# New places for the third weight pair of the down product, and the last quad's convolution ahead of the first sums

## The diff under test

It gives w2 (the place of pairs 2, 5, 8) a place that held units and halves of the gate product instead of one that held the cached rows, results and sums of the last quads; units 2 and 3, the rests, x0, x1 and the small tiles move too. On SP the first loads (w0, unit 0, x_rest) go ahead of store(41), and the other loads are put in the order in which their new places come free. On ACT gelu(43) ends `gate_up`, and in the first turn of `down` unit_high(2) goes ahead of the splits of w1's sums. On DVE unit_low(0,1) goes from between conv(42) and multiply(42) to behind take_c22(43), conv(43) and multiply(43) go ahead of the first sums, unit_low(2,0) from behind s(1,3) to behind s(1,4), and weight_sum(2) waits for `kept_rows(1)` (quad 43 stored, its sums made) in place of `blocks`. That wait for landed sums moves to SP, ahead of r2. At the end of the kernel invert(7) and finish(6) go ahead of gain_half(1), and the roots of the last rows are interleaved with the scalings.

```diff
-W_LO, W_HI = (49152, 194400, 94208), (161632, 77824, 12288)
-U_LO, U_HI = (65536, 120288, 143872, 127456), (113120, 4096, 151040, 40960)
-X_AT = (32768, 135680, 178016, 186208)
+W_LO, W_HI = (49152, 194400, 32768), (161632, 77824, 16384)
+U_LO, U_HI = (65536, 120288, 96672, 135680), (113120, 8192, 151040, 143872)
+X_AT = (0, 127456, 178016, 186208)
...
         def down_head():
+            sp.wait_ge(half.unit_split, 7 * NF)
+            sp.wait_ge(half.plus_step, 4 * NF)
+            for k in range(2):
+                Done.blocks(sp, k, 1 - k)
+            Done.blocks(sp, 0, 0)
+            tiles.load_w(sp, 0)
             half.made_wait(sp, last - 1, 1)
             tiles.load_unit(sp, 0)
...
+        def down_second():
+            half.made_wait(sp, last, 0)
             tiles.load_unit(sp, 1)
             tiles.load_rest(sp, 0)
...
             half.made_wait(sp, last, 1)
             tiles.load_w(sp, 1)
             half.made_wait(sp, last - 1, 6)
             load_x(2)
+            half.made_wait(sp, last, 2)
+            tiles.load_unit(sp, 2)
             load_x(3)
...
+        def down_third():
+            half.made_wait(sp, last, 6)
+            load_x(0)
+            tiles.load_w(sp, 2)
+            tiles.load_unit(sp, 3)
             sp.wait_ge(tails_done, 2 * NF)
             sp.dma_start(o["conv"], tails[:, :, :]).then_inc(tails_out, 16)
+            store(last)
+            tiles.load_rest(sp, 1)
+            Done.conv_rows(sp)
+            load_x(1)
             store_sums(last - 1)
-            store(last)
...
+            if t == QUADS - 2:
+                down_head()
             if t:
                 store(t - 1)
...
-        Done.gelu_last = staticmethod(lambda: gelu(QUADS - 1))
+        gelu(QUADS - 1)
...
             elif t == QUADS - 1:
+                tiles.unit_low(dve, 0, 1)
                 half.made_wait(dve, t, 1)
...
-            elif t == QUADS - 2:
-                tiles.unit_low(dve, 0, 1)
             multiply(t)
         Done.taken(dve)
         tiles.weight_sum(dve, 1, 2)
-        Done.conv_last = staticmethod(lambda: conv(QUADS - 1))
-        Done.multiply_last = staticmethod(lambda: multiply(QUADS - 1))
+        conv(QUADS - 1)
+        multiply(QUADS - 1)
...
-        done.all_rows(sp)
-        done.made(sp, QUADS - 1, 6)
-        tiles.load_w(sp, 2)
+        tiles.load_unit(sp, 4)
+        done.store_last()
+        for p in range(2):
+            done.blocks(sp, PAIRS - 1, p)
         tiles.load_rest(sp, 2)
-        done.conv_rows(sp)
-        for n in units_at(2):
-            tiles.load_unit(sp, n)
-        done.store_last()
...
-        between = {("s", 0, 3): [(tiles.unit_low, dve, 1, 0)], ("s", 1, 3): [(tiles.unit_low, dve, 2, 0)],
-                   ("s", 1, 4): [(done.conv_last,)], ("s", 2, 3): [(done.multiply_last,)],
+        between = {("s", 0, 3): [(tiles.unit_low, dve, 1, 0)], ("s", 0, 4): [(tiles.unit_low, dve, 2, 0)],
...
                 elif n == 1 and k == 1:
-                    for p in range(2):
-                        done.blocks(dve, PAIRS - 1, p)
+                    done.kept_rows(dve, 1)
+                    done.made(dve, QUADS - 1, 6)
                     for step in range(3):
                         tiles.weight_sum(dve, 2, step)
...
+        invert(7)
+        finish(6)
         gain_half(1)
-        invert(7)
```

More of the change, by code:

```diff
@@ L184 @@
 REST = 4
-W_LO, W_HI = (49152, 194400, 94208), (161632, 77824, 12288)
-U_LO, U_HI = (65536, 120288, 143872, 127456), (113120, 4096, 151040, 40960)
-R_LO, R_HI = (11264, 29696, 31744, 1024), (76800, 28672, 30720, 0)
-X_AT = (32768, 135680, 178016, 186208)
+W_LO, W_HI = (49152, 194400, 32768), (161632, 77824, 16384)
+U_LO, U_HI = (65536, 120288, 96672, 135680), (113120, 8192, 151040, 143872)
+R_LO, R_HI = (15360, 95232, 109984, 112032), (76800, 94208, 108960, 111008)
+X_AT = (0, 127456, 178016, 186208)
 def placed_memory(nc, prefix, items):
@@ L210, in down_memory @@
     items += [(X_AT[q], f"x{q}", [P, 4, 512], F32) for q in range(4)] + [(72704, "x_rest", [P, 2, 512], F32)]
-    items += [(2048, "gain0", [P, 512], F32), (110592, "gain1", [P, 512], F32)]
-    items += [(134624, "ss", [P, 16], F32), (134688, "inv", [P, 16], F32), (134752, "rstd", [P, 16], F32)]
+    items += [(104864, "gain0", [P, 512], F32), (106912, "gain1", [P, 512], F32)]
+    items += [(142848, "ss", [P, 16], F32), (142912, "inv", [P, 16], F32), (142976, "rstd", [P, 16], F32)]
     return placed_memory(nc, prefix, items)
@@ L2294, in kept_rows @@
             eng.wait_ge(sums_done, NF - 1 + p)
-        def all_rows(eng):
-            eng.wait_ge(a_ready, 2 * QUADS)
         def taken(eng):
@@ L2350, in down_head @@
               .then_inc(half.x_loaded[REST], 16)
-            half.made_wait(sp, last - 1, 2)
+        def down_second():
+            half.made_wait(sp, last, 0)
             tiles.load_unit(sp, 1)
-            half.made_wait(sp, last, 0)
             tiles.load_rest(sp, 0)
-            load_x(0)
-            tiles.load_rest(sp, 1)
             half.made_wait(sp, last, 1)
@@ L2385, in _ @@
             if t == QUADS - 2:
[L2386 to L2393, removed]
+                down_second()
+        down_third()
         Done.store_last = staticmethod(lambda: store_sums(QUADS - 1))
@@ L3000, in _ @@
                 if k == 1:
-                    done.gelu_last()
                     done.kept_rows(act, 0)
@@ L3005, in _ @@
                 tiles.weights_high(act, k + 1, 1)
[L3006 to L3010, removed]
             for n in sorted(units_at(k + 1)):
@@ L3014, in _ @@
             if k + 1 < PAIRS:
-                for group in range(2, 5) if k else ():
+                for group in range(2, 5):
                     tiles.weights_high(act, k + 1, group)
@@ L3037, in _ @@
             squares(n)
+        root(6)
         scale(5)
+        root(7)
         rest_squares(1)
-        for n in (6, 7):
-            root(n)
         scale(7)
@@ L3203, in _ @@
         dve.reciprocal(inv[:, RT - 1:RT], ss[:, RT - 1:RT]).then_inc(inverted.sem, 1)
-        finish(6)
         rooted.wait(dve, RT)
```

## What the kernel has to compute

```
h = RMSNorm(x);  p = h @ w_in
x = x + concat(GLA(p), mLSTM(p)) @ w_out
g, u = RMSNorm(x) @ w_g, RMSNorm(x) @ w_u         # 2816 columns each
gc = conv_b + sum_j conv_w[j] * (g shifted by j)  # causal, 3 taps
x = x + (gelu(gc) * u) @ w_d                      # the down product
y = RMSNorm(x) * norm_f
```

## Where the time went without the edit

| | us |
|---|---|
| median of three runs | 1408.01 |
| lowest and highest run | 1406.52, 1411.56 |
| the profiled execution | 1408.27 |
| its span, first to last instruction | 1406.5 |
| PE busy | 1340.4 (95%) |
| DVE, ACT, POOL busy | 853.7, 553.8, 632.1 |
| mean granted TensorE clock | 0.984 of full speed |

### One profiled run, no edit

The page is one execution under the profiler, slowest core; times in us unless marked ns, Lnnn a source line. Parts: engine busy times, 40 slices in busy tenths (PEclk is TensorE's granted clock), DMA queues, the critical chain, the costliest instruction groups (busy, mean ns, idle before and its releaser), DMA issues.

```text
span 1406.5 us, 23505 instructions
## 1 busy us (share of the span) xinstructions
PE 1340.4 (95%) x9135; PEld 1213.5 (86%) x9135; DVE 853.7 (61%) x1446; ACT 553.8 (39%) x1087; POOL 632.1 (45%) x595
## 2 busy tenths in 40 slices
PE   7999999999999999988999999999999887999995
PEld 7988888889998788878999999999999865787774
DVE  4454131547742555797676666766677667778775
ACT  5341242234322244655344444444444523333325
POOL 5131342458632344634444434444443656555635
PEclk9999999999999999999999999999999998999998
DMA  6222632344327675211323223221332642434323
GB/s 243 71 81 82 218 117 75 121 143 151 133 85 256 219 240 167 81 53 50 107 84 111 68 90 117 83 98 64 107 102 92 257 174 99 172 110 149 108 90 135
DMA packets 94014, 175.89 MB, mean 125 GB/s; under 512 B 8215, under 2 KB 50867, under 8 KB 93391
## 3 DMA queue, kind: packets, MB, share of 16 engines
q1 hardware_dynamic: 93759, 174.32, 35.7%
q10 hardware_dynamic: 144, 0.07, 0.0%
HBM read 119.37 MB, written 54.99 MB: 124 GB/s over the span
## 4 chain that ended last, share of the span: by engine, by line
PE 85%; DVE 7%; DMA 3%; issue 2%; ACT 1%; POOL 1%; SPq 0%; DVEq 0%; ACTq 0%; POOLq 0%
PE banks L110 15%; PE banks L112 15%; PE banks L111 15%; PE banks L93 11%; PE banks L95 10%; PE banks L94 10%; DVE d_u_lo L2887 1%; DVE d_x L3129 1%; PE banks L2071 1%; PE banks L1263 1%; DMA e_w_lo<-in_w 1%; DMA scratch_blocks<-f_ends 1%; PE banks L1320 1%; PE banks L2024 1%; DMA m_t_in<-scratch_pT 1%
## 5 line engine op out<-in xcount | busy, mean ns | idle before, releaser
L339 POOL TENSOR_TENSOR w_lo<-w_raw,w_hi 128x512 fp32r<-128x512 f32 x89 | 129.3, 1467 | 189.2 <-ACT w_hi L334 189.2
L2876 POOL TENSOR_TENSOR d_w_lo<-e_w_lo,d_w_hi 128x512 fp32r<-128x512 f32 x88 | 130.3, 1513 | 108.2 <-DVE e_w_lo L2859 75.3
L110 PE MATMUL banks<-f_t_hi,w_hi 128*128 128x256 f32 (+1 forms) x496 | 147.4, 297 | 5.5 <-ACT f_u L2438 3.3
L111 PE MATMUL banks<-f_t_lo,w_hi 128*128 128x256 f32 (+1 forms) x496 | 147.0, 296 | 0.0
L112 PE MATMUL banks<-f_t_hi,w_lo 128*128 128x256 f32 (+1 forms) x496 | 146.7, 296 | 0.0
L110 PE MATMUL banks<-d_w_hi,d_u_hi 128*128 128x512 f32 x308 | 123.5, 401 | 19.3 <-DVE d_u_lo L2887 14.3
L968 POOL TENSOR_TENSOR w_lo<-w_raw,w_hi 128x1024 fp32r<-128x1024 f32 x33 | 79.1, 2411 | 133.1 <-ACT w_hi L1045 133.1
L110 PE MATMUL banks<-f_b_hi,w_hi 128*128 128x320 f32 (+1 forms) x424 | 125.4, 296 | 3.4 <-DVE f_gate_sample L2632 2.2
L3129 DVE TENSOR_TENSOR d_x<-banks,d_x 128x1024 f32<-128x1024 f32 x96 | 101.9, 1084 | 41.1 <-PE banks L112 40.5
L112 PE MATMUL banks<-f_b_hi,w_lo 128*128 128x320 f32 (+1 forms) x424 | 125.1, 295 | 0.0
L111 PE MATMUL banks<-f_b_lo,w_hi 128*128 128x320 f32 (+1 forms) x424 | 125.1, 295 | 0.0
(11 more groups left out here) (347 smaller groups left out, 3515.7 us busy)
## 6 DMA issues: line engine op xcount, KB each, us to landing
w_raw<-in_w SPq DMA_DIRECT2D x81, 512.0 KB, 4.6
e_u_lo<-scratch_blocks SPq DMA_DIRECT2D x22, 896.0 KB, 6.3
e_w_lo<-in_w SPq DMA_DIRECT2D x22, 512.0 KB, 4.6
scratch_pN<-p_n_out SPq DMA_DIRECT2D x36, 256.0 KB, 2.1
scratch_pT<-p_t_out SPq DMA_DIRECT2D x36, 192.0 KB, 1.9
scratch_blocks<-f_kept SPq DMA_DIRECT2D x22, 256.0 KB, 2.0
scratch_blocks<-f_ends SPq DMA_DIRECT2D x22, 256.0 KB, 2.6
p_arena<-in_x SPq DMA_DIRECT2D x9, 512.0 KB, 5.8
```

Source lines behind the costliest of these rows:

```text
L110: pe.matmul(out, stat[0], mov[0], start=start, stop=False, skip_group_check=True)
L111: pe.matmul(out, stat[0], mov[1], start=False, stop=False, skip_group_check=True)
L339: pool.tensor_tensor(lo, self.unit_source(n), hi.bitcast(F32), ALU.subtract).then_inc(self.unit_split, 1)
L2876: pool.tensor_tensor(lo[:, x, :], self.mem_raw[f"w{i % 3}_lo"][:, x, :], hi[:, x, :].bitcast(F32), ALU.subtract)\
```

## Timing with the edit

Run time went down by 0.85%.

The changed kernel took 1396.83 us (median of four runs, 1395.37 to 1399.79) where the kernel before took 1409.42 (four runs): a ratio of 0.9915, 95% interval 0.9888 to 0.9941. The prediction said 1398.7. The profiled execution took 1397.57, with a span of 1395.8.

The account below looks back on a forecast made before the run. TensorE's waits bound the kernel, chiefly 14.31 us before p(4,1), plus the half clock behind long waits. Terms +0.1 + 2.0 - 0.6 - 0.65 - 9.43 - 0.8 = -9.4 gave 1398.7 us as median, range 1394 to 1404.5.

Parts of the forecast that it names:

- half clock +2.0: Behind the new wait before p(0,6): TensorE's clock at 0.50 for 12 matmuls, s(0,2) late, +2.0 us.
- no convolution -0.65: Visit 2: the 0.49 us TensorE wait for s(2,3) behind conv(43) goes, with its restart, -0.65 us.
- the end: Kernel end: finish(6) no longer behind gain_half(1) and the last reciprocal, last stores leave earlier, -0.8 us.
- The main term: Before weight_sum(2): DVE's 9.43 us wait for the last quads' sums to land goes whole, -9.43 us.
- The early load: SP, first weights ahead of store(41): w0 sent 4.25 us earlier, the 3.77 us wait before (43,2) gone.
- The front: Up to add_rest(0,0): 5.45 us gained are spent on conv(43) and multiply(43) put first; change +0.1 us.
- my two ends: Front, unit_low(0,1): expected at 2.20 us; at 1.08 the front would be 1.1 us less.
- The small orders: Moves of unit_low(0,1) (gain spent by the first sums), unit_low(2,0) (-0.6 us) and the end order (-0.8 us).
- The clock did not hold: Rival: full clock after one or both remaining TensorE waits, 2.0 us less each, 1396.7 to 1394.7; chance 0.20.
- The sums did not become the gate: Rival: weight_sum(2) waits for sums(43), behind a slow landing of sums(42): 1402.1 to 1404.8 us; chance 0.18.
- The low clock did not stay: Rival: clock stays at 0.50 through visits 2, 3 and 4, 19 us more, 1417.7 us; chance 0.06.
- no change: Rival: the wait before p(4,1) stays whole because another condition ends last, 1408 to 1410 us; chance 0.06.

Follow-up runs that it names:

- e3: Changed kernel with conv(43) back behind s(1,4), multiply(43) behind s(2,3), gelu(43) behind the splits of w1: 1402.91 us, ratio 0.9951.
- e2: Changed kernel with DVE again waiting, before weight_sum(2), until the last quads' sums have landed in DRAM: 1399.20 us, ratio 0.9929.
- e1: Changed kernel with store(41) put back ahead of the first loads (w0, unit 0, x_rest) on SP: 1404.43 us, ratio 0.9964.
- e9: Changed kernel with only unit_low(0,1) put back between conv(42) and multiply(42): 1399.63 us, ratio 0.9937.
- e8: The changed kernel itself run again, no edit: 1396.83 us (six runs), ratio 0.9909 to the kernel before.
- e7: Changed kernel with three small orders undone (unit_low(0,1), unit_low(2,0) and the end): 1402.65 us, ratio 0.9951.
- e4: Changed kernel with 17 extra unused matmuls before p(0,6) and 20 before p(4,1): 1393.84 us, ratio 0.9887.
- e5: Changed kernel with conv(43) behind add_rest(0,1), multiply(43) behind s(0,3), gelu(43) behind unit_high(2) and the second pair's splits: 1396.90 us, ratio 0.9913.
- e10: Changed kernel with only unit_low(2,0) put back behind s(1,3): 1399.85 us, ratio 0.9936.
- e11: Changed kernel with unit_low(2,0) put back behind s(1,3) and seven extra unused matmuls before p(2,1): 1399.99 us, ratio 0.9933.
- e6: e5 with 20 extra unused matmuls before p(4,1): 1395.63 us, ratio 0.9899.

## Review

### Why the prediction was right

The terms in order, from R0, with the two profiles of the changed kernel:

| stretch | predicted | measured | again |
|---|---|---|---|
| up to R0 | 0 | -0.9 | -2.7 |
| R0 to p(0,6) | +0.1 | -1.0 | -0.7 |
| p(0,6) to p(2,1): half clock +2.0, unit_low(2,0) -0.6 | +1.4 | +1.8 | +1.8 |
| p(2,1) to p(4,1): no convolution -0.65, weight_sum(2) -9.43 | -10.1 | -10.2 | -10.2 |
| p(4,1) to the last matmul | 0 | +0.9 | -0.3 |
| the end | -0.8 | -1.3 | -1.3 |

In total the forecast is 1.9 us off the median. That is less than the 5 us by which runs of one kernel differ, and errors of both signs stand in the table, so it does not prove the small terms.

**The main term held in size and path.** The 9.43 us went whole; DVE was the gate of p(4,1), with 4.80 us of waiting (predicted 4.9) and the clock at 0.50 (predicted). My sum put the term on three things together, the new place, the weaker condition and the earlier sums. e3 shows that without the early convolution the waiting comes back, e2 that the weaker condition is not needed with it; the new place alone has no run. weight_sum(2) began at 1150.87 where I had 1152.6, and sums(43) ended at 1146.95 where I had 1149.2: POOL's pieces of w1 began at 1126.25, not 1128.2, so the slack between the two was 3.9 us (forecast 3.4). Of these differences, as of the others in times of the span, 0.9 us lies ahead of R0.

**The early load** was forecast at 1097.5 for w0, came at 1096.22, and the wait before (43,2) went. e1 puts 2.7 to 4.4 us on it.

**The front** was forecast as even and came out 0.7 to 1.0 us better. The predicted 2.20 us for unit_low(0,1) were 1.37, between my two ends. The wait before p(0,6) was 4.29 us, and 3.36 in the repeat, where I had 5.7 and named 5 to 6 as a sign: TensorE came as forecast (p(0,1) at 1118.98), the first sums sooner (add_rest(0,0) at 1124.35, forecast 1126.4). One step of this part was wrong, the move of unit_low(0,1): I let it bring (43,5) forward by 1.2 us that were then spent, so that the first sums gained nothing. e9 puts 1.2 to 2.5 us at the first sums on it. The moved piece also fills the time that a low clock behind (43,5) costs, for which my sum has no term.

**The small orders** stand in the sum at -1.4 in all. The end measured -1.2 to -1.3. By the medians all three together are 5.8. Of the 6.5 in the profiles up to 4.1 go with low clocks: 0.9 by which DVE idled longer behind (43,5) than in e8, 1.9 behind p(2,1) and 1.3 behind p(4,1). No step taken alone brought the 1.9, and the last 1.3 rest on e8's clock of 0.62, where most profiles have 0.50. This part the sum left out, and I can't put it down to one order. Without them the change would have gained 7.1 us by the medians of e7's set (1409.74 to 1402.65), on the edge of what I called measurable.

**The rivals.** The clock did not hold, at either wait, in the changed kernel; e4 shows what it would have been worth: 3.3 to 4.25 us at the end of the span (299.81 against 303.13 and 304.06). The sums did not become the gate in the changed kernel, where both of their stores took 2.3 us to land; in e3 they did. The low clock did not stay: from 1136.91 it is at 1.00 until the wait before p(4,1). Nothing speaks for "no change".

### What to carry to other kernels

A wait that a change removes at one engine can come back at the next gate: here 3.4 and 9.5 us were removed, and 4.3 returned before p(0,6), because all DVE work between the last quad and the second visit stands in one row there; e5 moved the wait by three products and gained nothing. Look where GpSimd idles before counting the duration of vector work, and put vector work that needs nothing from TensorE where the engine would else wait for it: in e8 that hid what the low clock cost. Ask of each long TensorE wait what the clock does behind it, too: extra matmuls in it, whose result nothing reads, took about 2 us off at each of two waits.

### What the runs showed that I had not expected

**The clock behind a wait is not set by the wait's length.** TensorE's table by stretches for the 4 us behind p(0,6), of e10, e2 and e11, whose code is the same up to there and whose wait was 3.36 us in all three:

```profile
1127.52:1131.52 4.00, 4.00 (x9) 0.50 0.99 321
```

```profile
1126.97:1130.97 4.00, 4.00 (x9) 0.50 1.01 399
```

```profile
1126.49:1130.49 4.00, 4.00 (x17) 1.00 1.01 359
```

From p(0,6) to p(2,1) e10 took 11.36 us, e2 10.66 and e11 9.49. e2 and e11 are alike at the wait ahead of this one as well: 2.85 and 2.86 us before (43,5), with the clock at 1.00 behind it. Shorter waits go either way too: behind (43,5) the clock fell to 0.57 after 1.77 us (e8, e10) and stayed at 1.00 after 1.93 (the changed kernel); before p(2,1) a wait of 1.94 us (e7) lost it, and before p(0,6) waits of 2.05 and 2.06 (e6, e3) did not. The picture in the Trainium skill, TensorE: Matmul & The Clock Gate, "HAM oscillation — how this bites in real kernels" (a wait ahead of a group of matmuls starts the group at the low clock) holds behind p(4,1) wherever it was not filled, at 0.50 to 0.62, and only sometimes behind the shorter waits. What decides between e2 and e11 stays open. Each wait that goes the other way can be part of the spread of 5 us between runs of one kernel.

**The same DVE piece comes out short or long by where POOL stands.** weight_sum's first step took 2.31 us in e10 (from 1117.20) and 1.21 in e11 (from 1117.67), in the same code. POOL's timeline, e10 first, then e11:

```profile
1111.15 7.28 POOL L2879 TENSOR_TENSOR d_w_lo<-e_w_lo,d_w_hi 128x512 fp32r<-128x512 f32 x4
```

```profile
1110.38 6.41 POOL L2879 TENSOR_TENSOR d_w_lo<-e_w_lo,d_w_hi 128x512 fp32r<-128x512 f32 x4
```

In e10 POOL was on its pieces until 1118.43, 1.2 us into the step; in e11 until 1116.79, before the step began. Nothing was saved by it: in e11 two DVE pieces ahead of it, unit_low(0,0) and the first of conv(42), took 2.18 and 2.00 us where e10's took 1.08 and 0.90, and add_rest(0,0) came 33.03 us behind R0 in e11, 33.11 in e10.
